# Hymba-style decoder layer on 8 cores: another order of the first loads and of the convolution's second row of chunks

## The chip, the cores and the metric

One Trainium2 chip, 8 cores, each running the same program on its own data: one prompt sequence of 2048 tokens (16 meta tokens stand before it) and 16 of the 128 running sequences with 4 new tokens each. No data goes between the cores. The metric is the device time in microseconds (us) of the slowest core. Of the engines, TensorE (PE) does the matmuls, VectorE (DVE), ScalarE (ACT) and GpSimd (POOL) the elementwise work; SyncE (SP) only issues DMAs here. DMAs come from two queues above all: SP's (plain copies) and POOL's (copies that turn 32-bit weights into bf16 on the way).

## The reference, cut to what matters

```python
def _layer(x, ...):                       # x: rows of 1024, 16 meta rows first
    xn = _rmsnorm(x, norm1_g)
    z = xn @ w_in
    b_gate, c_gate, h, q, k, v, g = jnp.split(z, cuts, axis=-1)   # 3 x 512 for the convolution, 4 x 512
    u = c_gate * h
    ext = jnp.concatenate([conv_buf, u], axis=1)
    conv = sum(w_conv[j] * ext[:, j:j + L] for j in range(3))
    conv_out = b_gate * conv
    ...                                   # retention of 8 heads over chunks of 128 rows -> ret_out
    x = x + jnp.concatenate([conv_out, ret_out], axis=-1) @ w_out
    xn = _rmsnorm(x, norm2_g)
    x = x + (jax.nn.silu(xn @ w_gate) * (xn @ w_up)) @ w_down
    return x, new_conv_buf, S_new
```

## The kernel before

Four stages follow each other on PE: the convolution mixer, the retention with the output projection, gate and up of the FFN, and down. The change touches the first alone.

**Rows.** A core's rows are 18 tiles: tile 0 is the 16 meta rows, tiles 1 to 16 are 128 prompt rows each, tile 17 is the 64 sample rows. For each tile SP loads the rows into one of four places `X[:, t % 4]` (L371, from the loop at L386); ACT squares and sums them (`square1`, L928), POOL takes the power -1/2 (`rsqrt1`, L461), DVE (tiles 0 to 4, `scale1`, L1067) or ACT (the others, L958) scales them to bf16 in `xs`, PE transposes them with eight matmuls (`norm1_tr`, L650) and DVE writes them with the norm's gain as columns of `XT` (`columns1`, L1074). Tile t >= 4 is asked for only when the tile four before it has been scaled; tile 3 also waits until tile 2 has landed (L393), and SP does all of this in order.

**Items.** The convolution is the list `CONV`: item k is a block cc of 128 channels and a chunk of columns. Items 0 to 7 are the chunks 0:264 and 264:528 of the four blocks, 8 to 11 are 528:1040, 12 to 15 are 1040:1552, the rest 1552:2064 and the sample columns; 24 in all. An item has three products of eight matmuls, h, c and b (`conv_product`, L658). ACT copies h out (L938), DVE multiplies c with it (L1137), ACT starts the sum of three taps (L948), DVE adds two (L1155, L1158) and multiplies with b (L1163). `FRONT` says in which item a tile from 5 on is squared and scaled, `BACK` at the end of which item (one later) PE transposes it. Item 0 needs tiles 0 to 2, item 1 tiles 3 and 4; tile 3 is transposed between item 0's h and c, tile 4 after its b.

**Queue of POOL.** The convolution's weights are four blocks `cwb`, each with the three branches h, c, b. Block 0 comes as three DMAs of 256 KB (L490), blocks 1 to 3 as one of 768 KB each (L486), issued between the calls of `rsqrt1` and in item 1. In item 8 POOL issues a mask, the retention weights `WRET` in four DMAs of 1 MB (L515), waits for `csi`, does three small operations and issues the sample states `S0bf`, 1 MB (L523). The first matmul of the retention stage is L667's.

**Waits.** Each engine runs its own list in order; `w.wait_ge(name, n)` holds it until a semaphore has reached n.

Of the kernel before, what the change touches and what calls it, by code (L numbers as in the profile page):

```python
# [12 lines left out]
D = 1024  # L13
SEQ = 2048
NMETA = 16
DFF = 2816
NFF = DFF // 128
EPS = 1e-6
# [13 lines left out]
CONV += [(cc, c0, c0 + 512, 2) for c0 in (528, 1040) for cc in range(4)]  # L32
# [24 lines left out]
CARRIED = [k for k, x in enumerate(CONV) if x[2] != 264]  # L57
NCAR = len(CARRIED)
NC_EARLY = 5
FRONT = {1: 5, 2: 6, 4: 7, 5: 8, 6: 9, 7: 10, 8: 11, 9: 12, 10: 13, 11: 14, 12: 15, 13: 16, 14: 17}  # L60
# [64 lines left out]
def tile_item(t):  # L125
# [17 lines left out]
    "d_idf", "d_tabs", "d_par", "d_csi", "d_cs", "d_x0", "d_x1", "d_x2", "d_x3",  # L143
    "d_cw0b", "d_cw0c", "d_cw0h", "d_cw1", "d_cw2", "d_cw3", "d_wret", "d_wout", "d_smP", "d_s0bf", "d_s00", "d_s01",
# [58 lines left out]
def build_nc():  # L203
# [52 lines left out]
    R2.back()  # L256
    WRET = R2.bf(8 * 2048).rearrange("p (k n) -> p k n", k=8)
# [93 lines left out]
    with contextlib.ExitStack() as st:  # L351
        S = {n: st.enter_context(nc.semaphore(n)) for n in ENGINE_SEMS + DMA_SEMS}
        block = st.enter_context(nc.Block())

        def x_loaded(w, L):
            w.wait_ge("d_x%d" % (L % 4), 16 * (L // 4 + 1))
# [10 lines left out]
        def sync_prog(e):  # L367
# [18 lines left out]
            for t in range(18):  # L386
                if t >= 4:
                    if t - 4 < NC_EARLY:
                        w.wait_ge("dve_xs1", t - 4 + 1)
                    else:  # L390
                        w.wait_ge("act_xs1", t - 4 - NC_EARLY + 1)
                if t == 3:
                    w.wait_ge("d_x2", 16)  # L393
# [56 lines left out]
        def pool_prog(e):  # L450
# [6 lines left out]
            def rsqrt1(t):  # L457
                n = rows(t)
                w.wait_ge("pool_head", 3)
# [25 lines left out]
            def load_cw(cc):  # L485
                e.dma_start(out=CW[:, cc, :, :, :].rearrange("p b k n -> p (b k n)"), in_=cwb[cc]).then_inc(  # L486
                    S["d_cw%d" % cc], 16)

            def load_cw0(br, name):
                e.dma_start(out=CW[:, 0, br, :, :].rearrange("p k n -> p (k n)"),  # L490
                            in_=cwb[0][:, 1024 * br:1024 * br + 1024]).then_inc(S["d_cw0" + name], 16)

            load_cw0(2, "h")
            e.memset(X[:, :, D:D + 1], (D * EPS) ** 0.5).then_inc(S["pool_head"], 1)
            e.memset(neghalf[:, :], -0.5).then_inc(S["pool_head"], 1)
            e.memset(ubuf[:, :, 0:2], 0.0).then_inc(S["pool_head"], 1)
            rsqrt1(0)
            rsqrt1(1)
            load_cw0(1, "c")
            load_cw0(0, "b")  # L500
            rsqrt1(2)
            load_cw(1)
            rsqrt1(3)
            rsqrt1(4)
            load_cw(2)
            for k, (cc, c0, c1, off) in enumerate(CONV):
# [3 lines left out]
                if k == 1:  # L510
                    load_cw(3)
# [861 lines left out]
```

## Time and profile before

| | us |
|---|---|
| median of 3 runs (lowest to highest) | 852.87 (851.77 to 853.74) |
| profiled execution | 853.89 |
| its span, slowest core (of 842.4 to 852.4) | 852.4 |
| PE busy | 805.6 (95%) |
| DVE, ACT, POOL busy | 369.6, 239.8, 194.5 |

The profiled execution took 1.5 us more than its span, and 1.0 us more than the median. The busy row of PE in the page's 40 slices begins `2799997`: a slice is 21.3 us, so PE is 20% busy in the first, 70% in the second, and nearly full from there to the end. The granted clock of PE is 9 tenths or more in every slice but one (8 tenths in the second). The DMA row begins `7969907`.

### The profile page before, as it was taken

To read this page: it belongs to the slowest core of one execution; us is meant where nothing else is said; L and a number is where in the kernel's file an instruction comes from. 1 tells how busy PE (TensorE), PEld (TensorE's weight loads), DVE (VectorE), ACT (ScalarE), POOL (GpSimd) and SP (SyncE) were. 2 spreads that over 40 slices of the span, in tenths; PEclk is the share of its full clock that TensorE was granted. 3 is DMA by queue.
4 is the path that set the end of the run, shared out by engine and by line. 5 is a ranking of instruction groups with operands and counts; after the bars stand their busy time and mean duration, and the time that the engine had idled before them with its cause. 6 is when DMAs were issued, how large, how long until landed. Compare 5 with 4: busy or idle time off the path is not lost.

```text
span 852.4 us, 13651 instructions; the slowest of 8 cores (842.4 to 852.4 us)
## 1 busy us (share of the span) xinstructions
PE 805.6 (95%) x4882; PEld 425.6 (50%) x4936; DVE 369.6 (43%) x569; ACT 239.8 (28%) x445; POOL 194.5 (23%) x232
## 2 busy tenths in 40 slices
PE   2799997999989999899999999999999999999996
PEld 1664444555545454455555555555555544444442
DVE  2577666677858787652212222121212222322232
ACT  2375422354433444432111111111111101111111
POOL 2131014445565868520000000000000000000000
PEclk9899999999999999999999999999999999999999
DMA  7969907021121643217252525241311012333211
GB/s 150 229 191 191 208 1 127 31 96 74 64 75 64 141 153 128 88 41 198 53 99 50 100 50 98 51 75 25 50 25 26 1 50 98 112 113 123 98 70 55
DMA packets 23138, 78.25 MB, mean 92 GB/s; under 512 B 2640, under 2 KB 4432, under 8 KB 22304
## 3 DMA queue, kind: packets, MB, share of 16 engines
q0 software_dynamic: 7664, 27.92, 19.3%
q1 hardware_dynamic: 15120, 49.37, 17.0%
q8 instruction: 41, 0.67, 0.3%
q14 instruction: 25, 0.20, 0.1%
q10 hardware_dynamic: 288, 0.08, 0.1%
HBM read 85.68 MB, written 19.60 MB: 124 GB/s over the span
## 4 chain that ended last, share of the span: by engine, by line
PE 83%; issue 5%; POOL 5%; DVE 3%; DMA 2%; ACT 0%; POOLq 0%; DVEq 0%; SPq 0%; ACTq 0%
PE pb L909 19%; PE pb L865 19%; PE pb L869 19%; PE pb L658 10%; PE pb L667 10%; PE pb L776 3%; DMA sb_X<-xp 2%; POOL sb_ht L575 2%; POOL sb_wd L569 1%; PE pb L650 1%; POOL sb_gst L561 1%; DVE sb_wd L1084 1%; DVE sb_X L1214 0%; PE pb L785 0%; PE pb L706 0%
## 5 line engine op out<-in xcount | busy, mean ns | idle before, releaser
L865 PE MATMUL pb<-sb_xt,sb_gu 128*128 128x422 bf16 (+1 forms) x880 | 176.6, 343 | 1.8 <-DVE sb_wd L1265 1.8
L869 PE MATMUL pb<-sb_xt,sb_gu 128*128 128x422 bf16 (+1 forms) x880 | 176.1, 343 | 0.0
L1273 DVE TENSOR_TENSOR sb_ht<-pb,sb_sgate 128x422 bf16<-128x422 f32 (+1 forms) x110 | 65.9, 599 | 249.5 <-PE pb L869 249.5
L909 PE MATMUL pb<-sb_wd,sb_ht 128*128 128x512 bf16 (+1 forms) x733 | 160.8, 379 | 0.8
L667 PE MATMUL pb<-sb_ht,sb_xt 128*128 128x512 bf16 (+2 forms) x544 | 126.7, 383 | 1.5 <-issue 0.6
L1031 ACT ACTIVATE sb_sgate<-pb 128x422 f32<-128x422 f32 (+1 forms) x110 | 57.5, 523 | 247.2 <-PE pb L865 247.1
L865 PEld LDWEIGHTS pb<-sb_xt,sb_gu 128*128 128x128 bf16 x880 | 85.5, 97 | 74.0 <-issue 2.7
L869 PEld LDWEIGHTS pb<-sb_xt,sb_gu 128*128 128x128 bf16 x880 | 85.7, 97 | 72.8 <-issue 1.0
L909 PEld LDWEIGHTS pb<-sb_wd,sb_ht 128*128 128x128 bf16 (+1 forms) x748 | 73.6, 99 | 87.9 <-issue 0.4
L658 PE MATMUL pb<-sb_xt,sb_wd 128*128 128x512 bf16 (+2 forms) x567 | 93.5, 325 | 3.8 <-DVE sb_xt L1074 3.1
L667 PEld LDWEIGHTS pb<-sb_ht,sb_xt 128*128 128x128 bf16 (+2 forms) x560 | 53.8, 99 | 60.4 <-issue 3.1
L658 PEld LDWEIGHTS pb<-sb_xt,sb_wd 128*128 128x128 bf16 x576 | 51.4, 102 | 41.0 <-issue 3.9
L454 POOL DMA_DIRECT2D sb_gu<-gub x22 | 11.8, 539 | 240.8 <-PE pb L869 240.8
L776 PE MATMUL pb<-sb_ht 128*128 128x512 bf16 (+1 forms) x258 | 61.6, 380 | 0.8 <-issue 0.2
L1308 DVE TENSOR_TENSOR sb_X<-sb_X,pb 128x512 f32<-128x512 f32 (+1 forms) x34 | 23.4, 688 | 82.4 <-PE pb L909 82.4
L1056 ACT ACTIVATE sb_sgate<-sb_X 128x1025 bf16<-128x1025 f32 (+1 forms) x17 | 18.1, 1062 | 144.9 <-DVE sb_X L1308 144.9
L634 POOL TENSOR_TENSOR sb_stat<-sb_stat,sb_neghalf 128x1 f32<-128x1 f32 (+1 forms) x17 | 9.2, 540 | 197.1 <-ACT sb_sgate L1056 197.1
L776 PEld LDWEIGHTS pb<-sb_ht 128*128 128x128 bf16 (+1 forms) x272 | 24.8, 98 | 26.2
L1313 DVE SCALAR_TENSOR_TENSOR sb_X<-sb_X,sb_stat,sb_xs 128x1024 f32<-128x1024 f32 (+1 forms) x17 | 21.8, 1285 | 36.7 <-POOL sb_stat L634 36.7
L475 POOL TENSOR_TENSOR sb_wd<-sb_wd 128x512 bf16<-128x512 f32 x16 | 20.3, 1268 | 64.5 <-DVE sb_wd L1084 64.5
L975 ACT ACTIVATE sb_xs<-sb_X,sb_stat 128x1024 bf16<-128x1024 f32 (+1 forms) x17 | 19.5, 1149 | 47.8 <-POOL sb_stat L555 47.8
L1082 DVE TENSOR_TENSOR sb_wd<-pb,sb_wd 128x512 f32<-128x512 f32 (+2 forms) x35 | 24.0, 687 | 16.4 <-PE pb L667 16.3
(104 smaller groups left out, 696.9 us busy)
## 6 DMA issues: line engine op xcount, KB each, us to landing
sb_X<-xp SPq DMA_DIRECT2D x32, 512.0 KB, 5.0
yp<-sb_X SPq DMA_DIRECT2D x32, 512.0 KB, 2.7
sb_gu<-gub POOLq DMA_DIRECT2D x22, 512.0 KB, 5.2
sb_X<-yp SPq DMA_DIRECT2D x16, 512.0 KB, 3.5
sb_wd<-wdb POOLq DMA_DIRECT2D x11, 512.0 KB, 7.3
sb_ht<-wretb POOLq DMA_DIRECT2D x4, 1024.0 KB, 23.2
sb_wd<-cwb POOLq DMA_DIRECT2D x3, 768.0 KB, 12.0
sb_wd<-srT SPq DMA_DIRECT2D x8, 256.0 KB, 3.6
```

Source lines behind the costliest of these rows:

```text
L475: e.tensor_tensor(out=qrot[:n, :], in0=t1[:n, 0, :], in1=t2[:n, 0, :], op=ALU.add).then_inc(S["pool_q"], 1)
L658: ins = e.matmul(PB[bk][:, m0:m0 + c1 - c0], lhsT=CW[:, cc, br, kc, :], rhs=XT[:, kc, c0:c1], start=(kc == 0), stop=(kc == 7))
L667: ins = e.matmul(PB[bank][:n, :], lhsT=XT[:, kc, xcol(t):xcol(t) + n], rhs=WRET[:, kc, blk * 512:(blk + 1) * 512], start=(kc == 0), stop=( ...
L776: ins = e.matmul(PB[cb][:n, :], lhsT=MIXT[:, kc, mcol(t):mcol(t) + n], rhs=WOUT[:, kc, cb * 512:(cb + 1) * 512], start=(kc == 0), stop=(kc ...
L865: ins = e.matmul(PB[bg][:, :c1 - c0], lhsT=GU[:, f % 3, kc, 0:128], rhs=XT[:, kc, 16 + c0:16 + c1], start=(kc == 0), stop=(kc == 7))
L869: ins = e.matmul(PB[bu][:, :c1 - c0], lhsT=GU[:, f % 3, kc, 128:256], rhs=XT[:, kc, 16 + c0:16 + c1], start=(kc == 0), stop=(kc == 7))
L909: ins = e.matmul(PB[bk][:n, :], lhsT=HT[:, f, mcol(t):mcol(t) + n], rhs=WD[:, f, cb * 512:(cb + 1) * 512], start=(f == 0), stop=(f == NFF ...
L1031: e.activation(out=sgate[:, k % 2, :c1 - c0], in_=PB[gu_banks(k)[0]][:, :c1 - c0], func=AF.Silu).then_inc(S["act_silu"], 1)
L1082: e.tensor_tensor(out=t1[:n, r, :].rearrange("p (h t d) -> p h t d", h=8, t=2), in0=p4, in1=cs_t[:n, t, 0:1, :].unsqueeze(1).to_broadcast( ...
L1273: e.tensor_tensor(out=HT[:, f, c0:c1], in0=PB[gu_banks(k)[1]][:, :c1 - c0], in1=sgate[:, k % 2, :c1 - c0], op=ALU.mult).then_inc(S["dve_ht ...
L1308: e.tensor_tensor(out=xr, in0=xr, in1=PB[dn_banks(j)[cb]][:n, :], op=ALU.add).then_inc(S["dve_xd%d" % cb], 1)
L1313: e.scalar_tensor_tensor(out=X[:n, L % 4, 0:D], in0=X[:n, L % 4, 0:D], scalar=stat[:n, t, 5:6], in1=gf[:n, :], op0=ALU.mult, op1=ALU.mult) ...
```

## The change

Four things are done, all in the first stage.

1. The meta rows get a place of their own, `Xm` (in the region that `WRET` fills later), with a semaphore `d_xm`. So tiles 1 to 4 take the four places of `X` at once, and SP issues all four without a wait, behind the meta rows and the identity matrix (which was in ACT's queue). Tiles 5, 6 and 7 wait, besides for the place, for pieces of the weights: `cw1b`, `cw2c`, `cw3b`.
2. All convolution weights come in thirds (twelve DMAs of 256 KB) in POOL's queue; the first waits until tile 1 has landed.
3. The chunks 528:1040 are cut in halves, so the list has 28 items: 0 to 7 as before, 8 to 11 are 528:784, 12 to 15 are 784:1040, 16 to 19 are 1040:1552. `FRONT` begins in item 4 and the `WRET` block is issued in item 10.
4. In item 0, tile 4 is transposed before the b product, tile 4 is squared and scaled before the items begin, and tile 3's columns are written before DVE waits for item 0.

```diff
-CONV += [(cc, c0, c0 + 512, 2) for c0 in (528, 1040) for cc in range(4)]
+CONV += [(cc, c0, c0 + 256, off) for (c0, off) in ((528, 2), (784, 258)) for cc in range(4)]
+CONV += [(cc, 1040, 1552, 2) for cc in range(4)]
...
-CARRIED = [k for k, x in enumerate(CONV) if x[2] != 264]
+CARRIED = [k for k, x in enumerate(CONV) if x[2] not in (264, 784)]
...
-FRONT = {1: 5, 2: 6, 4: 7, 5: 8, 6: 9, 7: 10, 8: 11, 9: 12, 10: 13, 11: 14, 12: 15, 13: 16, 14: 17}
+FRONT = {4: 5, 5: 6, 7: 7, 8: 8, 9: 9, 10: 10, 11: 11, 12: 12, 13: 13, 14: 14, 15: 15, 16: 16, 17: 17}
...
-    "d_idf", "d_tabs", "d_par", "d_csi", "d_cs", "d_x0", "d_x1", "d_x2", "d_x3",
-    "d_cw0b", "d_cw0c", "d_cw0h", "d_cw1", "d_cw2", "d_cw3", "d_wret", "d_wout", "d_smP", "d_s0bf", "d_s00", "d_s01",
+    "d_idf", "d_tabs", "d_par", "d_csi", "d_cs", "d_xm", "d_x0", "d_x1", "d_x2", "d_x3",
+    "d_cw0b", "d_cw0c", "d_cw0h", "d_cw1b", "d_cw1c", "d_cw1h", "d_cw2b", "d_cw2c", "d_cw2h", "d_cw3b", "d_cw3c", "d_cw3h",
+    "d_wret", "d_wout", "d_smP", "d_s0bf", "d_s00", "d_s01",
...
+
+    Xm = R2.f32(D + 1)
+    R2.back()
...
+        def x_row(t):
+
+            return Xm[:rows(t), :] if t == 0 else X[:rows(t), t % 4, :]
+
...
-            w.wait_ge("d_x%d" % (L % 4), 16 * (L // 4 + 1))
+            if L == 0:
+                w.wait_ge("d_xm", 16)
+            else:
+                w.wait_ge("d_x%d" % (L % 4), 16 * ((L - 1) // 4 + 1))
...
-            for t in range(18):
-                if t >= 4:
-                    if t - 4 < NC_EARLY:
-                        w.wait_ge("dve_xs1", t - 4 + 1)
-                    else:
-                        w.wait_ge("act_xs1", t - 4 - NC_EARLY + 1)
-                if t == 3:
-                    w.wait_ge("d_x2", 16)
+            e.dma_start(out=Xm[:NMETA, 0:D], in_=meta).then_inc(S["d_xm"], 16)
+            e.dma_start(out=idf[:, :], in_=ident_d).then_inc(S["d_idf"], 16)
+            for t in range(1, 18):
+                if 5 <= t < 4 + NC_EARLY:
+                    w.wait_ge("dve_xs1", t - 4 + 1)
+                elif t > 4:
+                    w.wait_ge("act_xs1", t - 4 - NC_EARLY + 1)
+
+                if t == 5:
+                    w.wait_ge("d_cw1b", 16)
+                elif t == 6:
+                    w.wait_ge("d_cw2c", 16)
+                elif t == 7:
+                    w.wait_ge("d_cw3b", 16)
                 load_x(t, x_rows(t), rows(t))
...
-                w.wait_ge("pool_head", 3)
+                w.wait_ge("pool_head", 4)
...
-            def load_cw(cc):
-                e.dma_start(out=CW[:, cc, :, :, :].rearrange("p b k n -> p (b k n)"), in_=cwb[cc]).then_inc(
-                    S["d_cw%d" % cc], 16)
-
-            def load_cw0(br, name):
-                e.dma_start(out=CW[:, 0, br, :, :].rearrange("p k n -> p (k n)"),
-                            in_=cwb[0][:, 1024 * br:1024 * br + 1024]).then_inc(S["d_cw0" + name], 16)
-
-            load_cw0(2, "h")
+            def load_cw(cc, br, name):
+                e.dma_start(out=CW[:, cc, br, :, :].rearrange("p k n -> p (k n)"),
+                            in_=cwb[cc][:, 1024 * br:1024 * br + 1024]).then_inc(S["d_cw%d%s" % (cc, name)], 16)
+
...
+            e.memset(Xm[:, D:D + 1], (D * EPS) ** 0.5).then_inc(S["pool_head"], 1)
...
             rsqrt1(0)
+            w.wait_ge("d_x1", 16)
+            load_cw(0, 2, "h")
+            load_cw(0, 1, "c")
             rsqrt1(1)
-            load_cw0(1, "c")
-            load_cw0(0, "b")
+            load_cw(0, 0, "b")
             rsqrt1(2)
-            load_cw(1)
+            load_cw(1, 2, "h")
+            load_cw(1, 1, "c")
             rsqrt1(3)
+            load_cw(1, 0, "b")
+            load_cw(2, 2, "h")
             rsqrt1(4)
-            load_cw(2)
+            load_cw(2, 1, "c")
+            load_cw(2, 0, "b")
             for k, (cc, c0, c1, off) in enumerate(CONV):
...
                     rsqrt1(FRONT[k])
...
-                    load_cw(3)
-                if k == 8:
+                    load_cw(3, 2, "h")
+                    load_cw(3, 1, "c")
+                    load_cw(3, 0, "b")
+                if k == 10:
+                    w.wait_ge("dve_xs1", 1)
...
-                w.wait_ge("d_cw%d" % cc if cc else "d_cw0h", 16)
+                w.wait_ge("d_cw%dh" % cc, 16)
...
                 conv_product(k, 2, "pe_h")
                 if k == 0:
                     norm1_tr(3)
-                w.wait_ge("d_cw%d" % cc if cc else "d_cw0c", 16)
+                w.wait_ge("d_cw%dc" % cc, 16)
...
                 conv_product(k, 1, "pe_c")
-                w.wait_ge("d_cw%d" % cc if cc else "d_cw0b", 16)
+                if k == 0:
+                    norm1_tr(4)
+                w.wait_ge("d_cw%db" % cc, 16)
                 w.wait_ge("dve_mix", conv_prev(k))
                 conv_product(k, 0, "pe_b")
-                if k == 0:
-                    norm1_tr(4)
...
                     norm1_tr(BACK[k])
...
-            e.dma_start(out=idf[:, :], in_=ident_d).then_inc(S["d_idf"], 16)
...
             def square1(t):
...
-                w.wait_ge("pool_head", 1)
+                w.wait_ge("pool_head", 2)
...
-                e.activation(out=out, in_=X[:n, t % 4, :], func=AF.Square,
+                e.activation(out=out, in_=x_row(t), func=AF.Square,
...
-            for t in range(NC_EARLY - 1):
+            for t in range(NC_EARLY):
...
             for k, (cc, c0, c1, off) in enumerate(CONV):
...
-                if k == 0:
-                    square1(NC_EARLY - 1)
...
-                e.tensor_scalar(out=xs[:n, t % 2, 0:D], in0=X[:n, t % 4, 0:D], scalar1=stat[:n, t, 1:2], scalar2=None,
+                e.tensor_scalar(out=xs[:n, t % 2, 0:D], in0=x_row(t)[:, 0:D], scalar1=stat[:n, t, 1:2], scalar2=None,
...
             scale1(2)
             columns1(2)
             scale1(3)
+            scale1(4)
             for k, (cc, c0, c1, off) in enumerate(CONV):
...
+                if k == 0:
+                    columns1(3)
...
-                w.wait_ge("pool_head", 1)
+                w.wait_ge("pool_head", 4)
...
                 if k == 0:
-                    columns1(3)
-                    scale1(4)
                     columns1(4)
...
                     columns1(BACK[k])
...
-                    w.wait_ge("pool_head", 4)
+                    w.wait_ge("pool_head", 5)
...
-                w.wait_ge("pool_head", 6)
+                w.wait_ge("pool_head", 7)
```

## Rows read from the trace of the kernel before

**Rows 1.** Head of the page
```profile
span 852.4 us, 13651 instructions; the slowest of 8 cores (842.4 to 852.4 us)
```

**Rows 2.** Chain in order of time, core 0: start us, us, what
```profile
10.95 8.41 DMA sb_X<-xp
...
30.56 8.36 PE pb L658 x48
...
39.36 2.70 PE pb L658 x24
...
88.70 1.73 PE pb L658 x8
```

**Rows 3.** Timeline, core 0, L667: start us, us, engine, line, op, operands, count
```profile
118.22 3.62 PE L667 MATMUL pb<-sb_ht,sb_xt 128*16 128x512 bf16 x16
```

**Rows 4.** Spans and granted clock by core
```profile
core 3: 842.4 us, clock 0.994
```

**Rows 5.** Chain in order of time, core 3
```profile
24.96 1.07 PE pb L658 x8
```

**Rows 6.** Windows, core 0: stretch, us, PE, PEld, DVE, ACT, POOL busy, PEclk, DMA share, GB/s
```profile
25.00:30.00 5.00, 2.14 (x17) 1.33 (x15) 3.13 (x4) 1.56 (x3) 1.52 (x2) 0.95 0.98 299
30.00:35.00 5.00, 4.44 (x21) 3.02 (x22) 2.15 (x5) 1.49 (x4) 0.85 (x2) 0.50 0.92 195
```

**Rows 7.** Timeline, core 0, start: start us, us, engine, line, op, operands, count
```profile
7.34 1.06 ACT L928 ACTIVATE sb_ht<-sb_X 128x1025 bf16<-128x1025 f32 x1 [1.56 <-DMA sb_X<-xp]
...
13.31 0.74 DVE L1067 TENSOR_SCALAR sb_xs<-sb_X,sb_stat 128x1024 bf16<-128x1024 f32 x1
...
14.30 1.01 PE L650 MATMUL pb<-sb_ident,sb_xs 128*128 128x128 bf16 x8 [2.25 <-DVE sb_xs L1067]
15.42 1.23 DVE L1074 TENSOR_TENSOR sb_xt<-pb,sb_par 128x1024 bf16<-128x1024 bf16 x1 [1.37 <-PE pb L650]
...
16.90 1.92 PE L658 MATMUL pb<-sb_xt,sb_wd 128*128 128x264 bf16 x8 [1.58 <-DVE sb_xt L1074]
```

**Rows 8.** DMA queue of POOL, 12 to 16 us, thirds alone: packets, MB, share of 16 engines
```profile
q0 software_dynamic: 276, 0.51, 95.0%
```

**Rows 9.** DMA queue of POOL, 17 to 25 us: the 768 KB piece beside tiles
```profile
q0 software_dynamic: 138, 0.79, 59.2%
```

**Rows 10.** DMA queue of SP, 26 to 28 us, tiles alone
```profile
q1 hardware_dynamic: 209, 0.73, 106.0%
```

**Rows 11.** DMA issues at 50.85 us: engine op xcount, KB each, median us to landing
```profile
sb_X<-xp SPq DMA_DIRECT2D x1, 512.0 KB, 4.3
```

**Rows 12.** Timeline of ACT, core 0: items 6 and 7 with a tile each
```profile
50.69 0.36 ACT L938 COPY sb_ht<-pb 128x264 f32<-128x264 f32 x1
...
52.93 1.15 ACT L958 ACTIVATE sb_xs<-sb_X,sb_stat 128x1024 bf16<-128x1024 f32 x1 [0.43 <-POOL sb_stat L461]
53.98 0.36 ACT L938 COPY sb_ht<-pb 128x264 f32<-128x264 f32 x1
```

**Rows 13.** Timeline of POOL, core 0, the block of item 8
```profile
59.03 0.54 POOL L461 TENSOR_TENSOR sb_stat<-sb_stat,sb_neghalf 128x1 f32<-128x1 f32 x1 [1.45 <-ACT sb_xs L928]
...
60.10 2.12 POOL L515 DMA_DIRECT2D sb_ht<-wretb  x4
...
64.27 0.20 POOL L535 COPY sb_ht<-sb_ht 128x2 f32<-128x2 f32 x1
```

**Rows 14.** DMA queues 65 to 80 us; then tiles issued at 61.24 and 66.9
```profile
q0 software_dynamic: 261, 1.88, 79.4%
q1 hardware_dynamic: 246, 0.94, 21.4%
...
sb_X<-xp SPq DMA_DIRECT2D x1, 512.0 KB, 14.3
...
sb_X<-xp SPq DMA_DIRECT2D x1, 512.0 KB, 16.0
```

**Rows 15.** Timeline of ACT, core 0: square of tile 16
```profile
85.37 1.07 ACT L928 ACTIVATE sb_xs<-sb_X 128x1025 bf16<-128x1025 f32 x1
```

## The prediction

> **What bounds the kernel now.** I read the spans of the cores first, then the chain in order of time, then the timelines of the engines and the DMA queues in the first 90 us. The slowest core takes 852.4 us [rows 1, 4]. Its chain shows that from 30.56 us on PE runs almost without a break [rows 2], and the first matmul of the retention stage starts at 118.22 [rows 3]. What follows, 852.4 - 118.2 = 734.2 us, is not touched. So the change is worth what it moves that start. Ahead of 30.56 the chain is made of waits for tiles: tile 3, which SP asks for only after tile 2 has landed, takes 8.41 us, and tile 4 comes later still. Core 3, whose item 1 starts at 24.96 [rows 5], ends at 842.4 [rows 4]: 5.6 of the 10 us between the two cores lie ahead of item 1. The other loss is the clock: from 30 to 35 us the granted share is 0.50, that is 1.2 GHz, after a stretch in which PE was busy 2.14 of 5 us [rows 6]. Items 1 and 2 (48 matmuls) took 8.36 us [rows 2]; 24 of the same take 2.70 at 2.4 GHz from 39.36 on [rows 2], so 3.0 us went there.
>
> **Part 1: tiles 1 to 4 at once, meta rows apart.** Tile 1 is issued 0.45 us later (the identity goes first), but without weights beside it. I take its landing at 6.5, against the square's start at 7.34 now [rows 7]. After its square (1.25) and the power on POOL the DVE and PE chain is: scale 0.74, transposes 1.01, columns 1.23, twice [rows 7], with the small gaps seen there 6.6 us, from 8.6 to 15.3. So item 0's h starts at 15.3 instead of 16.90. Then h 1.92, tile 3's transposes 1.01, c 1.9, and tile 4's 0.6 to 20.7, its columns 1.23 to 22.1. The b product lies beside the columns. Item 1 starts at **22.2**, 8.4 us earlier. Its cover: tile 4 must land by 17.2 and the third for b by 20.7; four tiles end near 12 and cw0b near 17 (below), so nothing waits. As PE works nearly without a break from 15.3, I expect 2.4 GHz from item 1 on; if not, up to 3.0 us more.
>
> **Part 2: thirds in one queue.** Thirds alone moved 0.51 MB in 95.0% of 4 us, 134 GB/s, so one (0.262 MB) takes 1.96 us [rows 8]. The 768 KB piece moved 0.79 MB in 59.2% of 8 us, 167 GB/s, or 1.57 us a third [rows 9]. Nine thirds thus cost 3.5 us more DMA time than now. Tiles alone moved 0.73 MB in 2 us, 1.4 us a tile [rows 10]. The thirds' first bytes come near 8.8 (tile 1 landed 6.5, issue, and some 2.3 us from there to the first bytes, as the DMA rows of 10 to 14 us show it for the second third). To the landing of cw3b the engines have twelve thirds (23.5), the rest of tiles 3 and 4 (2.1) and tiles 5 and 6 (2.9): 8.8 + 28.5 = 37.3. Tile 7 is issued only then and needs 4.3 with little beside it [rows 11], so 41.9 with the issue. Items 2 to 6 get their thirds within 0.5 us of need.
>
> The rule against this part is the Trainium skill's, "DMA: Bandwidth & Descriptors", section Bandwidth: DMAs of 1 MiB or more reach 75% of peak and smaller ones less. The trace agrees in sign (134 against 167 GB/s). By that page's 2.0 us plus bytes over 436 GB/s, taken one after another, an estimate, a third would cost 2.6 us and the sum below would be 7.7 us higher.
>
> **Part 3: halves.** An item of 256 columns needs PE 2.62 us (24 x 109 ns, scaled from 112 for 264) plus 0.45 for a tile: 3.07. But ACT with a tile needs 3.29: copy to copy 50.69 to 53.98 [rows 12]. With tiles in items 8 to 15, all half size, ACT sets the pace where now PE does with 5.63 per item. That costs 8 x 0.22 = 1.8 us, and the doubled matmuls 0.25. From item 1's start (P) to ACT's square of tile 7 are 18.3 us: 3 items of 2.70 to item 4, and 10.2 in it, 5 and 6. That is 40.5, but tile 7 lands at 41.9, so 42.0 counts. From there to the end of tile 10's scale are four ACT items less the copy, 13.0: **55.0**. Call this I: POOL has just issued WRET (item 10), and SP issues tile 14. Now the same happens at 60.10 and 61.24 with tile 15 [rows 13, 14].
>
> **Part 4: more tiles behind WRET.** This is the price that I weigh most. From 65 to 80 us SP's queue moved 0.94 MB in 15 us, 63 GB/s, beside 1.88 MB of WRET [rows 14]: 8.3 us a tile. On other cores I read 0.95 to 1.01 MB; I take 7.8. The first tile behind WRET takes 14.3 [rows 14]. Now tiles 15, 16 and half-sized 17 come behind WRET and tile 16, landed at 66.9 + 16.0 = 82.9 [rows 14], is squared at 85.37 [rows 15], 2.5 us of slack at one tile per 5.63 us. Afterwards 14 does too, at a need of one per 3.29 us. Tile 14 lands at I + 14.3 (needed at 12.2), tile 15 at I + 22.1 (needed at 17.7), tile 16 at I + 29.9. After it come square, power and scale 3.1, transposes 0.45 and gaps 0.3: item 18 starts at I + 33.8 = **88.8**. The block of POOL (from 59.57 to 64.47, 4.9 us, of which a 5.63 us item hides all [rows 13]) exceeds a half item, and POOL's power for tile 11 comes 2.05 us late; that lies inside the wait for tile 14.
>
> A rule bears on this price. The Trainium skill, "DMA: Bandwidth & Descriptors", section Queues, rings and completion order, says that each DMA engine takes turns between queues, a whole packet from one before the next. The trace agrees: 261 against 246 packets [rows 14]; POOL's are larger, so the tiles get a third of the bytes.
>
> **The sum.** Item 14 starts at 88.70 now with tiles up to 15 transposed [rows 2]; item 18 afterwards with tile 16 too. From there to the retention stage are 118.2 - 88.7 - 0.45 = 29.05 us. So 88.8 + 29.05 = 117.85 and the span is 117.85 + 734.2 = 852.0, 0.4 below 852.4. The profiled execution took 1.5 more than its span and 1.0 more than the median, so I shift the median by the difference: 852.87 - 0.4 = **852.5**.
>
> **Rivals.**
> A (forecast, 0.54). The 8 us gained in front are given back behind WRET. For it: the tiles' rate there is the same on every core that I read. Own range 850 to 855: I by 2 us, the rate by 0.5 us a tile over two tiles.
> B (0.26). The tiles behind WRET come in time (tile 14 ahead of WRET's bytes, or a larger share for a deeper queue). Then item 12 starts 0.8 after I at 55.8, items 12 to 15 take 13.2 plus POOL's 2.05, items 16 and 17 take 11.3: item 18 at 82.3, and the span is 6.5 below A. Time 846.0. Against it: the queue of SP was never empty from 62 to 83 and got no more.
> C (0.12), slower. With twelve thirds at small size across eight cores a third takes 2.3 us and more, where 1.96 is from one core's 4 us. Each 0.1 moves cw3b, tile 7 and I by 1.2 us; from 2.15 us a third on the span is 854.7. At 2.3, 852.5 + 4.1 = 856.6. The page's rule above leads to the same place. For it: 8.41 us for tile 3 on core 0 with two thirds beside it.
> D (0.08). The first part doesn't do what it says: four tiles in one queue delay tile 1, or the clock stays at 1.2 GHz. Item 1 at 25 and I at 57: 854.5, and slower by 3.0 with the clock.
>
> **How the numbers follow.** A measurement of this kernel can tell about 0.2%, 1.7 us, from no change: faster is below 851.2, slower above 854.6. A gives 0.12 faster, 0.34 same, 0.08 slower; B 0.25 faster and 0.01 same; C 0.02 same and 0.10 slower; D 0.03 same and 0.05 slower: 0.37, 0.40 and 0.23 in all. The range takes B and half of C: 845.5 to 856; A's alone is 850 to 855.
>
> **What the profile would show.** Right: item 1's matmuls near 22 without 0.50 in the clock after 25; cw3b landing near 37; ACT idle in its squares of tiles 14 to 16 for DMA waits, 2, 4 and 4 us; the retention stage near 118. Wrong in part 4, if those squares follow the copies at once and the stage starts near 111. Wrong in part 2, if tile 7 lands after 44. The prediction fails most easily in I, since each us in it is a us in the time.

## The result, and the profile after

The changed kernel takes 855.0 us (median of 20 runs) where the kernel before takes 854.2 (median of the 20 beside them): ratio **1.0018**, 95% interval 1.001 to 1.0025. So it is slower by 0.18%, 1.5 us. Medians here and below are over all executions, while ratios and intervals leave out the few, of any kernel, in which one die or both ran at a lower granted clock and took 4% to 18% longer; this shifts no median by more than 0.8 us. The forecast was 0.4 us less than before: the sign is the other one, and the size is under the 1.7 us that the prediction held to be measurable. The profiled execution took 854.09 us with a span of 852.5, against 853.89 and 852.4 before. The retention stage starts at 116.2 to 119.8 on the eight cores; before, it was 110.1 to 118.2.

The change brings item 1 forward and loses this again behind `WRET`. The prediction worked on core 0 alone. Over all eight cores the profiles show more (us, earliest to latest core, mean in brackets; before_late and wret_late are experiments described below, the first with the old front):

| | item 1 starts | from there to the retention stage | the retention stage starts |
|---|---|---|---|
| before | 25.0 to 31.6 (27.8) | 84.9 to 87.7 (86.5) | 110.1 to 118.2 (114.2) |
| before_late | 26.2 to 32.2 (28.9) | 84.9 to 87.0 (86.3) | 112.2 to 118.6 (115.3) |
| changed | 22.0 to 24.0 (23.0) | 94.2 to 96.9 (95.5) | 116.2 to 119.8 (118.5) |
| wret_late | 22.8 to 23.6 (23.2) | 86.6 to 87.5 (87.1) | 109.7 to 111.1 (110.3) |

So the front gains 6.5 us on core 0 (30.56 to 24.02) but 4.7 in the mean, and the part behind item 1 costs 9.0 in the mean. The mean core reaches the retention stage 4.3 us later than before; only the slowest core, which the metric takes, comes out nearly even. The chain of the changed kernel's slowest core, 7, in order of time (start us, us, what):

```profile
16.44 1.92 PE pb L681 x8
...
22.16 13.66 PE pb L681 x120
...
36.27 2.70 PE pb L681 x24
...
62.73 21.06 DMA sb_X<-xp
...
85.90 1.16 ACT sb_xs L978
...
87.30 0.95 PE pb L673 x8
88.25 6.51 PE pb L681 x24
94.76 0.34 PE pb L673 x8
95.10 23.62 PE pb L681 x192
...
118.85 3.61 PE pb L690 x16
```

L681 is the convolution's matmul, L673 the transposes, L690 the retention's first. Items 1 to 5 now run without a gap from 22.16 on; in [rows 2] item 1 begins at 30.56, which is core 0; core 7 itself began it at 25.99 before. Then the chain leaves PE for tile 16, which lands at 83.8. Item 18 starts at 88.25, where [rows 2] has the old item 14, with the same columns left, at 88.70. The kernel's text shows that items 16 to 19 need none of the late tiles: their columns end at 1552, and tiles 13 to 16 hold 1552 to 2064. PE stands still because each engine works through its list in order and the tile's transposes come first.

ScalarE's timeline shows which tiles are late, the squares of tiles 12 to 17 of the changed kernel, core 7 (start us, us, engine, line, what, and in brackets the idle time before it with its releaser):

```profile
59.52 1.06 ACT L950 ACTIVATE sb_xs<-sb_X 128x1025 bf16<-128x1025 f32 x1
...
62.81 1.06 ACT L950 ACTIVATE sb_xs<-sb_X 128x1025 bf16<-128x1025 f32 x1
...
68.37 1.06 ACT L950 ACTIVATE sb_xs<-sb_X 128x1025 bf16<-128x1025 f32 x1 [2.17 <-DMA sb_X<-xp]
...
75.84 1.06 ACT L950 ACTIVATE sb_xs<-sb_X 128x1025 bf16<-128x1025 f32 x1 [4.08 <-DMA sb_X<-xp]
...
83.92 1.06 ACT L950 ACTIVATE sb_xs<-sb_X 128x1025 bf16<-128x1025 f32 x1 [4.47 <-DMA sb_X<-xp]
...
88.69 1.06 ACT L950 ACTIVATE sb_xs<-sb_X 64x1025 bf16<-64x1025 f32 x1 [1.17 <-DMA sb_X<-xsamp]
```

Tiles 14, 15 and 16 cost waits of 2.2, 4.1 and 4.5 us (2, 4 and 4 were forecast), tile 17 another 1.2. The kernel before has no such wait after 40 us; its tile 16 is squared with no idle time before it [rows 15]. The queues meanwhile, 65 to 80 us (packets, MB, share of 16 engines), are what [rows 14] had: 0.97 MB for the tiles beside 1.98 of `WRET`.

```profile
q0 software_dynamic: 271, 1.98, 81.7%
q1 hardware_dynamic: 268, 0.97, 20.1%
```

One row was not forecast. Windows of core 7 (stretch, us, busy of PE, PEld, DVE, ACT, POOL, granted clock, DMA share, GB/s):

```profile
70.00:80.00 10.00, 6.56 (x42) 3.40 (x43) 4.81 (x9) 4.58 (x7) 1.11 (x4) 1.00 1.00 192
80.00:90.00 10.00, 7.72 (x37) 3.59 (x35) 5.31 (x7) 4.69 (x8) 0.74 (x3) 0.87 0.99 200
90.00:100.00 10.00, 10.00 (x51) 4.40 (x50) 6.42 (x10) 3.64 (x6) 0.89 (x3) 0.96 1.08 248
```

In the gaps between the late tiles PE is busy 6.6 and 7.7 of 10 us, and part of the next stretch runs at the lower clock of 1.2 GHz (granted clock 0.87 and 0.96): item 18 takes 6.51 us where the same 24 matmuls take 5.18 at 2.4 GHz. On core 0 the clock falls inside the waits instead (0.83 in 70 to 80) and item 18 takes 5.18. Item 18 is slow on three cores, 1, 6 and 7.

### The profile page after: what moved, and what is told of

Same layout as the page of the kernel before. It is cut to its first block, busy times and chain, and to the rows that moved or that the text cites. A ratio compares the mean times of both kernels' runs of the same rounds, so it can differ in the third digit from the quotient of the medians.

```text
span 852.5 us, 13988 instructions; the slowest of 8 cores (849.5 to 852.5 us)
## 1 busy us (share of the span) xinstructions
PE 807.6 (95%) x5032; PEld 433.4 (51%) x5032; DVE 371.6 (44%) x585; ACT 241.1 (28%) x453; POOL 197.6 (23%) x239
## 4 chain that ended last, share of the span: by engine, by line
PE 80%; POOL 6%; issue 5%; DVE 4%; DMA 3%; ACT 1%; POOLq 0%; DVEq 0%; SPq 0%; ACTq 0%
PE pb L932 19%; PE pb L888 19%; PE pb L892 19%; PE pb L690 10%; PE pb L681 7%; PE pb L799 3%; DMA sb_X<-xp 3%; POOL sb_ht L598 2%; POOL sb_wd L592 1%; POOL sb_gst L584 1%; DVE sb_wd L1104 1%; POOL sb_stat L479 1%; DVE sb_X L1235 1%; ACT sb_xs L950 0%; PE pb L673 0%
## 5 line engine op out<-in xcount | busy, mean ns | idle before, releaser
L690 PE MATMUL pb<-sb_ht,sb_xt 128*128 128x512 bf16 (+2 forms) x560 | 129.1, 384 | 0.3 <-DVE sb_X L1235 0.2
L681 PE MATMUL pb<-sb_xt,sb_wd 128*128 128x512 bf16 (+3 forms) x672 | 92.0, 297 | 2.3 <-DVE sb_xt L1094 2.3
L690 PEld LDWEIGHTS pb<-sb_ht,sb_xt 128*128 128x128 bf16 (+2 forms) x560 | 54.0, 99 | 60.5 <-issue 3.5
L681 PEld LDWEIGHTS pb<-sb_xt,sb_wd 128*128 128x128 bf16 x672 | 59.2, 99 | 31.0 <-issue 5.0
L472 POOL DMA_DIRECT2D sb_gu<-gub x22 | 11.8, 540 | 240.8 <-PE pb L892 240.8
L799 PE MATMUL pb<-sb_ht 128*128 128x512 bf16 (+1 forms) x272 | 64.1, 380 | 0.0
L799 PEld LDWEIGHTS pb<-sb_ht 128*128 128x128 bf16 (+1 forms) x272 | 24.8, 99 | 26.2
L1334 DVE SCALAR_TENSOR_TENSOR sb_X<-sb_X,sb_stat,sb_xs 128x1024 f32<-128x1024 f32 (+1 forms) x17 | 21.8, 1284 | 36.7 <-POOL sb_stat L657 36.7
L673 PE MATMUL pb<-sb_ident,sb_xs 128*128 128x128 bf16 (+2 forms) x144 | 12.1, 233 | 21.1 <-DVE sb_xs L1087 12.5
```

The source lines that it names most:

```text
L681: ins = e.matmul(PB[bk][:, m0:m0 + c1 - c0], lhsT=CW[:, cc, br, kc, :], rhs=XT[:, kc, c0:c1], start=(kc == 0), stop=(kc == 7))
L690: ins = e.matmul(PB[bank][:n, :], lhsT=XT[:, kc, xcol(t):xcol(t) + n], rhs=WRET[:, kc, blk * 512:(blk + 1) * 512], start=(kc == 0), stop=( ...
L799: ins = e.matmul(PB[cb][:n, :], lhsT=MIXT[:, kc, mcol(t):mcol(t) + n], rhs=WOUT[:, kc, cb * 512:(cb + 1) * 512], start=(kc == 0), stop=(kc ...
L1334: e.scalar_tensor_tensor(out=X[:n, L % 4, 0:D], in0=X[:n, L % 4, 0:D], scalar=stat[:n, t, 5:6], in1=gf[:n, :], op0=ALU.mult, op1=ALU.mult) ...
```

## The experiments

Theory: the gain in front is real, and the block of item 10 (`WRET`) takes it back, since tiles 14 to 17 share the DMA engines with 4 MB. Rivals: POOL's own time in that block; the clock in the gaps; the halves; or a front that never got faster. Each run's ratio is to the kernel before, with its 95% interval.

**wret_late: the block four items later.**

```diff
-                if k == 10:
+                if k == 14:
```

> The changed kernel with POOL's WRET block in item 14 instead of 10, nothing else. Theory (the 8 us won in front are lost because tiles 14 to 17 travel behind WRET): tiles 14 to 17 are now asked for ahead of WRET, ACT waits for no tile between 50 and 100 us (10.7 us now), POOL's late power (2 us) comes once, at tile 15; WRET, issued near 67, lands near 102; the retention stage starts near 111.5 instead of 118.85 and the span is 845 to 846. Rival (the halves with ACT at 3.29 us an item and POOL's block hold the front back by themselves): no more than 2 us better, span 850 or more. Rival (WRET now lands too late): PE waits ahead of the retention stage, span 848 or more.

Measured: 846.9 us, **0.9913** (0.9892 to 0.9934), spans 840.2 to 844.8. The retention stage starts at 109.7 to 111.1. The chain of its slowest core, 1, never leaves PE from 54.98 on:

```profile
70.56 5.18 PE pb L681 x24
75.74 0.45 PE pb L673 x8
76.18 5.18 PE pb L681 x24
...
87.33 23.62 PE pb L681 x192
```

There are no waits for a DMA after 40 us on any core. Nothing else changed, so the block's place costs the changed kernel some 8 us (118.5 against 110.3 in the mean of the cores). That leaves open whether the bytes or POOL's block of instructions did it.

**late_split: the DMAs at item 14, the rest of the block at item 16.**

```diff
-                if k == 10:
+                if k == 14:
...
+                if k == 16:
```

> The changed kernel with WRET's DMAs in item 14 and the rest of that block (the wait for csi, a copy, two memsets, the DMA of S0bf) in item 16. Theory (with WRET out of the tiles' way the only loss left of the block is POOL's late power, 2.4 us once): ACT's longest wait for POOL falls from 2.4 to 0.5 us, the retention stage starts 2 us earlier than with WRET in item 14 alone (109.7 to 111 there), near 108.5, the span is 838 to 842. Rival (DVE or PE sets the pace there, not ACT): no difference from the late block, span 840 to 845.

Measured: 846.3 us, 0.9897 (0.9874 to 0.9919), inside wret_late's interval. The split does what it should on POOL; the waits view of wret_late's core 1 and then of late_split's core 7, 40 to 110 us (who waits for whom: us in total, times, longest):

```profile
ACT sb_xs L978 <- POOL sb_stat L479: 5.5, 9, 2.4
```

```profile
ACT sb_xs L979 <- POOL sb_stat L479: 3.8, 9, 0.5
```

The long wait of 2.4 us is gone, and from item 1 to the retention stage all eight cores take 86.6 us. Wret_late's cores take the same 86.6 where the clock stays at 2.4 GHz. So POOL's late power, priced at nothing in the prediction because it lay inside another wait, costs nothing without that wait either. The start was expected near 108.5 and is at 109.3 to 111.5, as late as in wret_late: the theory was missed, and its rival, no difference, held.

**wret_12: a dose between.**

```diff
-                if k == 10:
+                if k == 12:
```

> The changed kernel with the block in item 12. Between item 10 (tiles 14 to 17 behind WRET, 10.6 us of waits) and item 14 (none, retention stage 7 to 9 us earlier). Theory (each tile behind WRET takes 7.8 us and the first 14.3): tiles 16 and 17 are behind it, tile 16 lands 2 to 3 us late, ACT waits 2 to 3 us for it, the start is 2 to 3 us later than with item 14: 112 to 114, span 844 to 847. Rival (any tile behind WRET costs the whole): 850 or more.

Measured: 849.6 us, 0.9944 (0.9926 to 0.9962); retention from 112.5 to 114.9. At most two tiles wait, shorter (core 7, 40 to 110 us; cores 4 and 6 wait for none):

```profile
ACT sb_xs L950 <- DMA sb_X<-xp: 2.2, 1, 2.2
ACT sb_xs L950 <- DMA sb_X<-xsamp: 1.5, 1, 1.5
```

The longest span is 848.0, 1.0 above the expected range. Block at item 10, 12 and 14: 855.0, 849.6, 846.9 us, or ratios of 1.0018, 0.9944 and 0.9913. The price follows the number of tiles behind the block.

**before_late: the same move in the kernel before, a control.**

```diff
-                if k == 8:
+                if k == 11:
```

> A control: the kernel before, with its block in item 11 instead of 8. Theory (there no tile came late behind WRET, since an item takes 5.63 us and ACT never waited for a DMA after 40 us): no change, ratio 0.998 to 1.002. Rival (a later WRET helps by itself, by less load on the memory or an earlier power on POOL): faster by 0.4% or more. If WRET lands too late (issued near 76 on core 0, 35 us): slower.

Measured: 854.6 us, 0.9998 (0.9985 to 1.001). In the old kernel, with a tile wanted every 5.63 us, the block costs nothing where it stands. The price comes only together with something that the change brought. It isn't the faster front alone: whole_items below has that front, its block issued from 51.8 us on (core 5), and items of 5.63 us, and on none of its cores does ScalarE wait for a DMA after 45 us. The early block costs when tiles are wanted every 3.29 us, in the halves.

**wret_narrow: the same bytes in pieces of 1 KB.** If the DMA engines took turns piece for piece, small pieces would give the tiles most of the bytes.

```diff
-                        e.dma_start(out=WRET[:, 2 * b:2 * b + 2, :]...
-                                    in_=wretb[:, 4096 * b:4096 * b + 4096])...
+                        e.dma_start(out=WRET[:, :, 512 * b:512 * b + 512],
+                                    in_=wretb.rearrange("p (k n) -> p k n", k=8)[:, :, 512 * b:512 * b + 512])...
```

> The changed kernel with WRET's four DMAs cut by columns instead of by rows of the weight: the same 1 MB each, at the same place, but pieces of 1 KB where they were 8 KB. Theory (each DMA engine takes one piece from POOL's queue and one from SP's in turn, so the tiles' share goes by the size of the pieces): a tile behind WRET takes 3 to 6 us instead of 7.5 to 14, ACT's waits for tiles 14 to 16 fall from 10.7 us to under 1, the retention stage starts near 111.5, the span is 845 to 846. Rival (total bandwidth: WRET and the tiles together are more than the memory gives): the tiles are as late as now, span 852.

Measured: 853.1 us, 0.9997 (0.9981 to 1.0012); retention from 114.3 to 118.4. The queues of core 3, 65 to 80 us:

```profile
q0 software_dynamic: 1139, 1.15, 71.3%
q1 hardware_dynamic: 392, 1.42, 30.3%
```

The tiles got 1.42 MB in 15 us (95 GB/s) instead of 0.97, but not most of the bytes: three of POOL's packets go for one of SP's (1139 to 392), where the large pieces went one for one. Turns piece for piece are refuted, and the expected span of 845 to 846 us was missed (850.2). The rival, tiles as late as with large pieces, fails too, since ScalarE waits 0.9 to 6.7 us for them and not 11 to 12. The Trainium skill, "DMA: Bandwidth & Descriptors", section Queues, rings and completion order, says that an engine drains a whole packet, of several descriptors, before it switches. 1139 against 392 would fit that, if several pieces of 1 KB make up one such packet; that grouping is not shown. Much of the gain is paid away again: both queues together moved 2.57 MB, 171 GB/s, instead of 197, and POOL's four issues took 3.51 us instead of 2.12, with a wait of ScalarE of 3.9 us for POOL's power behind them:

```profile
55.15 3.51 POOL L538 DMA_DIRECT2D sb_ht<-wretb  x4
```

**double_b: the clock rival.** The b products of items 15 to 17 are computed twice (the second pass overwrites the first with the same sum), so that PE is busier in the gaps.

```diff
-                conv_product(k, 0, "pe_b")
+                conv_product(k, 0, "pe_b", 2 if k in (15, 16, 17) else 1)
```

> The changed kernel with the b products of items 15, 16 and 17 done twice (24 more matmuls, 4.3 us of PE, into the gaps in which PE waits for tiles 14 to 16). Theory (the gaps let PE's clock fall to 1.2 GHz for a while behind them, which costs 1.3 to 1.8 us in item 16 to 18): the granted clock stays at 1.00 from 60 to 100 us, the retention stage starts 1.3 to 1.8 us earlier, near 117.2, span 851. Rival (the clock plays no part, only the gaps do): start unchanged at 118.9 or later by what doesn't fit, up to 4.3 us.

Measured: 855.1 us, 1.0016 (1.0003 to 1.0029). The clock is restored, but not the time. Windows and chain of core 7:

```profile
80.00:90.00 10.00, 9.25 (x55) 4.40 (x54) 4.85 (x8) 5.00 (x7) 1.05 (x4) 1.00 1.00 202
90.00:100.00 10.00, 10.00 (x56) 4.58 (x54) 8.32 (x12) 4.79 (x7) 0.92 (x4) 1.00 1.03 258
```

```profile
64.42 21.60 DMA sb_X<-xp
...
90.15 5.18 PE pb L681 x24
```

Item 18 takes 5.18 us again, but begins at 90.15, since tile 16 landed at 86.0 and not 83.8: this core's item 1 began at 23.9, not 22.2. The expected start near 117.2 was missed (117.1 to 120.8 on the eight cores). From item 18 to the retention stage it takes 29.26 us against 30.60 in the changed kernel. The clock's price on such a core is thus 1.34 us, and it is a consequence of the late tiles, not a second cause. What the tiles set stays: from item 1 to the retention stage the cores take 95.0 to 96.8 us here and 94.2 to 96.9 in the changed kernel.

**whole_items and late_whole: are the halves needed?** Both have the chunk 528:1040 whole again and 24 items; tile k + 2 is squared in item k. The block stands at item 8 and, in late_whole, at item 10.

```diff
-CONV += [(cc, c0, c0 + 256, off) for (c0, off) in ((528, 2), (784, 258)) for cc in range(4)]
-CONV += [(cc, 1040, 1552, 2) for cc in range(4)]
+CONV += [(cc, c0, c0 + 512, 2) for c0 in (528, 1040) for cc in range(4)]
...
-FRONT = {4: 5, 5: 6, 7: 7, 8: 8, 9: 9, 10: 10, 11: 11, 12: 12, 13: 13, 14: 14, 15: 15, 16: 16, 17: 17}
+FRONT = {k: k + 2 for k in range(3, 16)}
```

> The changed kernel with the second row of chunks whole again (24 items, a tile from 5 on in each of items 3 to 15, WRET's block in item 8). Theory (the halves bring tiles 14 to 16 into need at one per 3.29 us behind WRET, where whole items of 5.63 us need them no faster than they come): the first part keeps its gain; tiles 5 to 7 are needed 2 to 4 us before they land, since SP holds them back for weights, which costs 2 to 4 us, then no waits for tiles; retention stage near 110 to 112, span 844 to 846. Rival (WRET delays tiles whatever the items are): ACT still waits 5 us or more for tiles behind WRET, span 849 or more.

> The changed kernel with the second row of chunks whole (24 items, tiles 5 to 17 in items 3 to 15) and the block in item 10. Theory (the halves are needed because tiles 5 to 8 land between 29 and 40 us and the first half needs two of them where the whole chunk needs four): the waits seen with the block in item 8 stay, 3 to 5 us for tile 7 or 8 before item 8 and 5 times 1.6 us for DVE's columns; from item 1 to the retention stage 91 to 96 instead of 86.6. Rival (the halves cost 1.8 us by ACT's pace and win nothing): 85 to 88.

Measured: 855.7 us, 1.0017 (1.0003 to 1.003), and 857.0 us, 1.0028 (1.0017 to 1.004). The first was expected at a span of 844 to 846 and missed it (855.3); moving the block does not mend it. The chain of late_whole, core 4:

```profile
50.78 1.23 DVE sb_xt L1093
...
52.26 5.34 PE pb L680 x24
...
75.03 1.24 DVE sb_xt L1093
...
76.51 5.34 PE pb L680 x24
```

At the start of every whole chunk PE waits some 1.4 us for the last tile's columns, four times in all (40 to 120 us), and the waits view adds 2.9 us for the scale of tile 7, which lands only at 42.1:

```profile
PE pb L680 <- DVE sb_xt L1093: 5.7, 4, 1.6
PE pb L672 <- ACT sb_xs L977: 2.9, 1, 2.9
```

From item 1 to the retention stage the cores of the two kernels take 92.0 to 97.5 us, and not 86.6. But this doesn't show that the halves are needed. The kernel before has whole chunks too, and waits for no columns there; its core 3, chain in order of time, then PE's row for columns, 20 to 120 us:

```profile
46.77 5.18 PE pb L658 x24
51.95 0.45 PE pb L650 x8
52.40 5.18 PE pb L658 x24
```

```profile
PE pb L658 <- DVE sb_xt L1074: 1.5, 1, 1.5
```

The one wait of 1.5 us stands ahead of item 1. The difference is in `FRONT`: the kernel before squares tile 8 in item 5, whole_items and late_whole square it in item 6, so that its transposes end just before item 8, which needs it; tiles 12 and 16 are one item later in the same way. The two experiments thus changed two things, the halves and the place of the tiles, and the waits for columns (5.7 us here) go with the place. Whole chunks with the faster front and the tiles as early as before were not run. What the halves cost does show: at an undisturbed clock item 1 to the retention stage takes 86.6 us in wret_late and late_split and 84.9 in the kernel before (core 7) and before_early (three cores). That is 1.7 us, where the prediction had 1.8 and 0.25.

**before_early: part 1 alone on the kernel before.** The meta rows have their own place and the four tiles are issued at once; weights, items and the order in item 0 stay.

```diff
...
+            e.dma_start(out=Xm[:NMETA, 0:D], in_=meta).then_inc(S["d_xm"], 16)
+            e.dma_start(out=idf[:, :], in_=ident_d).then_inc(S["d_idf"], 16)
+            for t in range(1, 18):
+                if 5 <= t < 4 + NC_EARLY:
+                    w.wait_ge("dve_xs1", t - 4 + 1)
...
```

> The first part alone, on the kernel before: meta rows in their own place, identity on SP, tiles 1 to 4 asked for at once; weights, items and WRET's block as before. Theory (the 8 us of front are real, and whole items do not need tiles faster than they come behind WRET): item 1 starts near 23 to 25 on all cores; tiles 5 and 6, needed in items 1 and 2, cost 1 to 4 us; retention stage 111 to 114, span 845 to 849. Rival (block 1 of the weights, in one DMA beside six tiles, comes so late that item 2 waits for it): item 2 at 30 or later, span 850 or more.

Measured: 850.7 us, 0.995 (0.9932 to 0.9968), spans 843.1 to 848.4. Item 1 starts at 26.4 to 28.9, later than expected: ScalarE squares tile 4 only after item 0's h copy, although it has been idle for 6 us (core 5):

```profile
12.57 1.06 ACT L936 ACTIVATE sb_ht<-sb_X 128x1025 bf16<-128x1025 f32 x1 [0.49 <-DMA sb_X<-xp]
...
19.95 0.38 ACT L946 COPY sb_ht<-pb 128x264 f32<-128x264 f32 x1 [6.23 <-PE pb L667]
20.23 1.06 ACT L936 ACTIVATE sb_ht<-sb_X 128x1025 bf16<-128x1025 f32 x1
```

Tile 1 is late too: its square starts at 9.3 to 10.7 on the eight cores, where it was at 6.6 to 8.6 before and is at 6.8 to 8.1 in the changed kernel, whose first weights wait for it. So part 1 by itself is worth 0.5%, more than the whole change. It gains on the slow cores only: the latest item 1 is at 28.9 and not 31.6, the mean at 27.6 and not 27.8. The rest of the change brings item 1 down to 22 to 24, and puts four tiles behind `WRET` at a faster pace.

**late_big: wret_late with blocks 1 to 3 of the weights in one DMA of 768 KB each.**

```diff
-            load_cw(1, 2, "h")
-            load_cw(1, 1, "c")
+            load_block(1)
...
```

> The changed kernel with the block in item 14, and blocks 1 to 3 of the weights in one DMA of 768 KB each again (tiles 5 to 7 wait for whole blocks). Theory (thirds move at 167 GB/s, as the big pieces do, and only order and size differ): blocks land as early as their last thirds, item 1 unchanged; item 2 waits for block 1's end, near 22, which is no wait; ACT waits at most 2 us for tiles 5 to 7; from item 1 to the retention stage 86.6 to 89. Rival (thirds matter, by the tiles' larger share beside them or by the earlier h and c): 90 or more.

Measured: 848.4 us, 0.9934 (0.9916 to 0.9951), its interval overlapping wret_late's, the kernel that it differs from by the weights alone. From item 1 to the retention stage a core takes 87.5 to 89.0 us instead of 86.6 to 87.5, and item 1 starts at 23.2 to 25.6. The chain of core 0:

```profile
12.26 11.66 DMA sb_wd<-cwb
...
23.99 11.84 DMA sb_X<-xp
...
39.87 2.70 PE pb L679 x24
```

The whole block lands at 23.9, and the tile issued then needs 11.8 us beside the next two; it holds PE. The thirds let the tiles in between. Against wret_late the ratio is higher by 0.0021, some 1.8 us; as the intervals overlap, the thirds' worth shows in the stretch behind item 1 and not surely in the time.

**late_split_pow: tile 1's power ahead of POOL's weight issues, tile 2's behind the first of them.**

```diff
+            rsqrt1(1)
...
+            rsqrt1(2)
...
-            rsqrt1(1)
...
-            rsqrt1(2)
```

> The kernel with the late, split block, and in POOL's start the powers of tiles 1 and 2 ahead of the weights' issues: tile 1's power, then block 0's h, tile 2's power, then the other thirds (now two issues of 0.6 us stand between tile 1's landing and its power, and one before tile 2's). Theory: tile 1's power ends 0.8 us earlier, and with it the chain to item 0; cw0h lands 1.3 us later, at 15 to 16, still in time; item 1 starts 0.6 to 1.2 us earlier, on the mean of the cores near 23.0 instead of 23.9. From item 1 to the retention stage stays 86.6 us. Ratio to the kernel before 0.988 to 0.990. Rival (item 0 then waits for the weights): item 1 as now or later.

Measured: 847.2 us, 0.9915 (0.9898 to 0.9933): no gain over late_split. Tile 1's square to item 0's h takes 8.7 to 8.8 us instead of 9.2, so the issues did cost 0.5 us; but item 1 moves only from 21.8 to 24.6 where it was 22.7 to 24.9. Tile 1's square begins at 7.1 to 9.1 on these cores, a scatter four times that gain. And behind item 1 the cores take 86.6 to 88.2 us instead of 86.6; core 4, the earliest with item 1, then waits 2.0 us for a tile. So here the 0.5 us are paid back, and whether they could be had otherwise stays open.

Best of all are late_split, wret_late and late_split_pow, which no run here tells apart: about 1% below the kernel before and the changed one.

## Why the prediction was right or wrong

**Part 1 is the step that failed, by its size.** It forecast that item 1 starts 8.4 us earlier; on the same core it was 6.5. Tile 1 was to land at 6.5 and item 0's h to start at 15.3. The chain of core 0 in the changed kernel:

```profile
1.96 5.92 DMA sb_X<-xp
...
8.49 0.68 POOL sb_wd L504
...
9.17 0.54 POOL sb_wd L504
...
9.72 0.59 POOL sb_stat L479
...
17.16 1.92 PE pb L681 x8
...
24.02 13.66 PE pb L681 x120
```

It lands at 7.88 and its square starts at 7.96, later than the 7.34 of [rows 7] and not at 6.5. What stands beside it on the DMA engines matters, as before_early shows; how much the other tiles, the identity and the scatter between executions have each is not shown. And POOL, released by the landing, issues two thirds before it takes tile 1's power: the square ends at 9.1, the power starts at 9.72. These are 1.4 and 0.6 us, and h is 1.9 us late (17.16). From h to item 1 are 6.86 us, 6.9 by the working. Over the cores tile 1's square starts at 6.8 to 8.1 and item 1 at 22.0 to 24.0; the forecast of 22.2 is that of the best cores. The clock part held: 1.00 from 20 to 50 us, no 0.50.

**Part 2 erred the other way.** A third was to take 1.96 us, by 4 us of one queue [rows 8]. Thirds alone on core 7, 16 to 24 us:

```profile
q0 software_dynamic: 729, 1.33, 110.3%
```

That is 166 GB/s, so 1.6 us a third. The 167 GB/s of [rows 9] came from a queue with 59% of the engines' time, scaled up; blocks of 768 KB alone in the queue, in late_big, moved 1.08 to 1.30 MB in 8 us (14 to 22 us), and thirds 1.30 to 1.37. `cw3b` landed at 34.6 and not 37.3, tile 7 at 38.2 and not 41.9, and it held nothing: no wait for a DMA stands before its square. Rival C, slow thirds, has no support. The Trainium skill, "DMA: Bandwidth & Descriptors", section Bandwidth, says to batch DMAs to 1 MiB or more for 75% of peak or more. Between 256 and 768 KB no such effect of size shows here: pieces of 256 KB that follow each other in one queue are no slower.

**Part 3 held in the pace, and was 0.6 us short in the stretch to I.** With a tile each, ACT's copies follow at 3.29 us (47.56, 50.86, 54.15 on core 7). From tile 7's square to I are 13.6 us on cores 0 and 7 (42.54 to 56.17, 40.68 to 54.31), where 13.0 was forecast. Errors cancel in part in I, 1.8 us late from part 1 on core 0 and 1.5 us early by part 2: SP issues tile 14 at 56.2 on core 0 and 54.3 on core 7, where 55.0 was forecast.

**Part 4, the price weighed most, held.** Tile 16 was to land at I + 29.9: it lands at I + 29.3 on core 0 and I + 29.5 on core 7. Item 18 starts at I + 33.5 and I + 33.9; 33.8 was forecast. The experiments show the mechanism (wret_late, wret_12, before_late) and exclude the clock (double_b) and, at the late place, POOL's block (late_split) as its cause; POOL's instructions without the bytes were not run at item 10. Rival B, tiles in time, would have given 846.0; its condition is met in wret_late, and that gives 846.9.

**The sum.** The retention stage starts at 118.88 on core 0 and 118.85 on core 7, 1.0 later than the 117.85 forecast. On core 0 that is I (1.2), less 0.4 from there to item 18, plus 0.2 behind it. On core 7 I is 0.7 early, and the clock behind the gaps takes 1.3, a cost with no term in the sum, though the working knew it from 30 to 35 us [rows 6]; the rest is 0.4. So the same 1.0 us has another make-up on each core, and that it is the same is chance. What follows took 733.5 and 733.7 us instead of 734.2. So the span is 852.5 against 852.0. Of the 2.5 us between the forecast 852.5 and the median 855.0, 1.4 is the base: the same kernel before gave 852.87 in 3 runs and 854.24 in 20. The remaining 1.1 is what the forecast missed and what one profile can't tell. In difference terms, -0.4 was forecast and about +1.5 was measured. The stage's start explains 1.0 of these 1.9, of which the stages behind it give 0.5 to 0.7 back in the profiled execution; the rest isn't resolved. It isn't simply the core with the slowest front that sets the time: core 7 ends last with item 1 at 22.16, and cores 1 and 6, which reach the retention stage last (119.8 and 119.7), end 2.3 us before it. What the working left out is that core 0 of the kernel before was among the slowest in front: its gain of 6.5 us isn't that of the others (4.7 in the mean), while the price behind item 1 is paid by all (7.2 us on core 0, 9.0 in the mean). The runs agree: over the executions that the ratios use, the mean of the eight spans is 851.3 us in the changed kernel, and 848.0 to 849.2 in the kernel before, run beside the experiments.

The mechanism of the price, tiles behind `WRET`, was right. The cancellation was forecast as 8.4 us against 8.0; on core 0 it was 6.5 against 7.2, and the sign was lost in that difference.

## What to carry to other kernels

When a stage gets faster ahead of a bulk prefetch, count again how many small loads now fall behind it, by the rate that they get beside it and the pace at which they are wanted; moving one bulk issue four items later turned +0.2% into -0.9%. Work a forecast out on fast and slow cores: a gain that only the slow ones have can stand against a price that all pay. Take landings of the first transfers from several cores, as they scatter by more than the terms of the chain. A run that leaves one part out must leave the rest in place: here whole chunks came with later tiles, and the halves' use stays open.

## What the runs showed of the hardware beyond the expected

- With 1 KB pieces beside 4 KB ones the two queues don't take turns one for one but 1139 to 392, and both together fall from 197 to 171 GB/s.
- Four DMAs of 1 MB took POOL 2.12 us to issue with contiguous rows and 3.51 us with eight pieces a row.
- The granted clock fell in a stage in which PE was busy 6.6 to 8 of 10 us, standing still up to 2.5 us at a time, and the next 24 matmuls took 6.51 us instead of 5.18 (core 7). Clock falls also move what follows the first stage: in the changed kernel it takes 730.5 us on core 6 and 733.6 on core 7, whose granted clock is 0.97 from 220 to 280 and from 340 to 400 us where core 6 has 1.00. That is more than several of the differences discussed here.
- DMAs of 256 KB with a cast, one behind the other in POOL's queue, moved 1.30 to 1.37 MB in 8 us (163 to 171 GB/s), those of 768 KB 1.08 to 1.30 MB.
